# Re-ordering the input side of a hybrid attention layer: later x splits, earlier w_in pieces, roots behind the copies

**Profiler page.** One profiled execution on the slowest core, in us unless ns is written; L12 is line 12 of the kernel. 1 busy time (PEld: TensorE's weight loads), 2 busy tenths in 40 slices (PEclk: granted clock), 3 DMA queues, 4 the chain that ended last, 5 costly groups with the idle time before them and its releaser, 6 DMA issues. The chain is left out here.

```text
span 513.3 us, 9483 instructions; the slowest of 8 cores (509.2 to 513.3 us)
## 1 busy us (share of the span) xinstructions
PE 492.1 (96%) x3619; PEld 464.9 (91%) x3619; DVE 312.9 (61%) x593; ACT 246.1 (48%) x462; POOL 128.8 (25%) x280
## 2 busy tenths in 40 slices
PE   7987989999999999999998999999999999999996
PEld 7986979999999999999997897988998999899985
DVE  4587776686348663487767546365555555555553
ACT  3656743645326452456553443354545444544550
POOL 1466883471633532334404200000000000000000
PEclk9998999999999999999999999999999999999999
DMA  6964912211002110023220240266556666666622
GB/s 129 308 182 176 291 53 83 82 43 42 1 2 86 40 42 1 3 82 123 84 83 2 79 128 0 92 241 193 178 195 186 184 177 199 186 181 179 196 81 82
DMA packets 17757, 60.23 MB, mean 117 GB/s; under 512 B 2224, under 2 KB 2480, under 8 KB 17712
## 3 DMA queue, kind: packets, MB, share of 16 engines
q1 hardware_dynamic: 17712, 59.63, 37.5%
HBM read 58.57 MB, written 1.05 MB: 116 GB/s over the span
## 5 line engine op out<-in xcount | busy, mean ns | idle before, releaser
L1133 PE MATMUL proj_ps<-w_hi,xT_hi 128*128 128x256 f32 x456 | 134.1, 294 | 5.9 <-DVE w_lo L914 2.9
L1135 PE MATMUL proj_ps<-w_hi,xT_lo 128*128 128x256 f32 x456 | 129.9, 285 | 0.0
L1134 PE MATMUL proj_ps<-w_lo,xT_hi 128*128 128x256 f32 x456 | 129.8, 285 | 0.0
L1133 PEld LDWEIGHTS proj_ps<-w_hi,xT_hi 128*128 128x128 f32 x456 | 88.1, 193 | 7.7 <-issue 3.9
L1352 DVE TENSOR_TENSOR w_lo<-w_stage,w_hi 128x1024 fp32r<-128x1024 f32 x60 | 73.5, 1225 | 31.5 <-ACT w_hi L1329 31.5
L1134 PEld LDWEIGHTS proj_ps<-w_lo,xT_hi 128*128 128x128 f32 x456 | 88.3, 194 | 0.3
L1135 PEld LDWEIGHTS proj_ps<-w_hi,xT_lo 128*128 128x128 f32 x456 | 88.1, 193 | 0.0
L1329 ACT ACTIVATE w_hi<-w_stage 128x1024 fp32r<-128x1024 f32 x60 | 63.2, 1054 | 30.2 <-PE s_ps L1401 29.4
L1250 PE MATMUL up_ps<-xT_hi,w_hi 128*128 128x256 f32 (+1 forms) x272 | 76.6, 282 | 0.5 <-PEq L354 0.3
L1252 PE MATMUL up_ps<-xT_hi,w_lo 128*128 128x256 f32 (+1 forms) x272 | 76.5, 281 | 0.0
L1251 PE MATMUL up_ps<-xT_lo,w_hi 128*128 128x256 f32 (+1 forms) x272 | 76.5, 281 | 0.0
(11 more groups left out here) (143 smaller groups left out, 925.0 us busy)
## 6 DMA issues: line engine op xcount, KB each, us to landing
w_stage<-w_up_in SPq DMA_DIRECT2D x32, 512.0 KB, 4.1
w_stage<-w_down_in SPq DMA_DIRECT2D x32, 512.0 KB, 5.0
w_stage<-w_in_in SPq DMA_DIRECT2D x16, 512.0 KB, 4.6
w_stage<-w_out_in SPq DMA_DIRECT2D x8, 512.0 KB, 3.3
probs<-x_in SPq DMA_DIRECT2D x6, 512.0 KB, 8.8
mix<-x_in SPq DMA_DIRECT2D x4, 512.0 KB, 11.3
w_stage<-w_in_in SPq DMA_DIRECT2D x4, 256.0 KB, 7.6
v_b<-x_columns_in SPq DMA_DIRECT2D x2, 512.0 KB, 8.9
```

The costliest lines, as they stand in the source:

```text
L1133: nc.tensor.matmul(out, xT_hi[:, t, k, :], hi[:, :, k, :], start=(k == 0), stop=False)
L1134: nc.tensor.matmul(out, xT_hi[:, t, k, :], lo[:, :, k, :], start=False, stop=False)
L1135: ins = nc.tensor.matmul(out, xT_lo[:, t, k, :], hi[:, :, k, :], start=False, stop=(k == KT - 1))
```

**Timings so far.**

| quantity | value |
| --- | --- |
| time, median of 3 | 513.93 us |
| the profiled execution: its own time, its span | 515.11 us, 513.3 us |
| spans of the 8 cores | 509.2 to 513.3 us |
| TensorE matmul busy (3619 matmuls) | 492.1 us, 96% |
| VectorE, ScalarE, GpSimd busy | 312.9, 246.1, 128.8 us |
| TensorE idle behind VectorE's `w_lo` at L1133 | 2.9 us, once |
| GpSimd's scaling of w_in pieces, one | 1865 ns |
| matmuls between 40 and 50 us and between 80 and 90 us | 42, 89 |

**Task.**

```python
hn = rms_norm(h, attn_norm_gain[layer])
proj = hn @ w_in[layer]                      # q, k, v of both head groups
qa, ka, va, qb, kb, vb = jnp.split(proj, SPLITS, axis=-1)
qa = apply_partial_rope(rms_norm(qa, q_norm_a[layer]), cos, sin)   # ka, qb, kb likewise
...
oa, _ = banded_attention(qa, ka, va, WINDOW_A - 1, sinks_a[layer])  # window 128, 8 heads, 2 kv heads
ob = dilated_attention(qb, kb, vb)           # (128,1), (512,4), (2048,16), 8 heads
mix = jnp.concatenate([oa, ob], axis=-1)
h = h + mix @ w_out[layer]
hn = rms_norm(h, mlp_norm_gain[layer])
h = h + jnp.square(jax.nn.relu(hn @ w_up[layer])) @ w_down[layer]
```

**Patch.** The splits and sums of x tiles 5 to 10 stand two to three halves later. The sum of squares of tile 4 goes from VectorE to ScalarE. Pieces 4 and 5 stand ahead of the first norm, with "constants" behind that norm, and the reads of chunk 4 and the first two query chunks are interleaved with them. In the first unit the query norm, the first key norm and the scaling of pieces 6 and 7 stand one or two halves later. In the other units the root of the query norm and the turning of the third key group stand at the end of gap 8, behind the first scores. Piece 4 is loaded ahead of columns 5, piece 5 ahead of columns 6.

```diff
@@ -81,7 +81,7 @@
 X_LOADS = [("rows", j) for j in range(TURNED)] + [(k, j) for j in range(TURNED, TILES) for k in ("columns", "rows")]
 X_RING = 6
 
-SUMMED_DVE = (3, 4)
+SUMMED_DVE = (3,)
 SUMMED_ACT = tuple(j for j in range(TILES) if j not in SUMMED_DVE)
 
 
@@ -232,6 +232,10 @@
     return [("turn_qk", GROUP_AT[kind, u, t0], b)]
 
 
+
+LATE_READS = CHUNKS_A + Q_TILES
+
+
 def schedule():
 
 
@@ -247,26 +251,30 @@
     steps += [("piece", 0), ("piece", 1), rest, ("warm",), ("squares", 0), turn_x(1)[0], ("chunk", 0, 1)]
     steps += [("x_inv", 0), turn_x(1)[1], ("weigh", 2)]
     steps += [("chunk", 1, 0), ("read", 0), ("squares", 1)] + turn_x(2) + [("x_inv", 1), ("squares", 2), ("chunk", 1, 1)]
-    steps += [("squares", 3), ("read", 1), ("squares", 4)]
-    steps += [("chunk", 2, 0)] + turn_x(3) + [("x_inv", 2), ("weigh", 3), ("piece", 2), ("chunk", 2, 1), ("read", 2), ("x_inv", 3)]
-    steps += [("chunk", 3, 0)] + turn_x(4) + [("piece", 3), ("weigh", 4), ("chunk", 3, 1), ("read", 3)]
-    steps += [("chunk", 4, 0), ("x_split", 5), ("weigh", 5), ("constants",), ("chunk", 4, 1), ("read", 4), ("squares", 5)]
+    begin, rest = turn_x(3)
+    steps += [("squares", 3), ("chunk", 2, 0), begin, ("read", 1), rest, ("x_inv", 2), ("weigh", 3), ("chunk", 2, 1), ("piece", 2)]
+    begin, rest = turn_x(4)
+    steps += [("chunk", 3, 0), begin, ("read", 2), rest, ("squares", 4), ("weigh", 4), ("chunk", 3, 1), ("piece", 3), ("x_inv", 3)]
+    steps += [("chunk", 4, 0), ("read", 3), ("weigh", 5), ("chunk", 4, 1)]
     halves = 2 * CHUNKS_U
     gaps = [[[] for _ in range(halves)] for _ in range(UNITS)]
     for u in range(UNITS):
         g = gaps[u]
-        norms = {5 if u == 0 else 6: ("q", u, 0), 13: ("k_b", u, 0), 21: ("k_b", u, 4)}
+        norms = {6: ("q", u, 0), 15 if u == 0 else 13: ("k_b", u, 0), 21 + (u + 1 == UNITS): ("k_b", u, 4)}
         if u == 0:
-            for k, j in enumerate(range(TURNED + 1, TILES)):
-                g[2 * k + 2] += [("x_split", j), ("squares", j)]
-            g[0] += [("piece", 4), ("norm", 0), ("norm_root", 0)]
-            g[1] += [("piece", 5), ("norm", 1)]
-            g[2].append(("norm_root", 1))
-            for at, b in ((5, 4), (11, 5)):
+            for k, j in enumerate(range(TURNED, TILES)):
+                g[2 * k + 4].append(("x_split", j))
+                g[2 * k + 5].append(("squares", j))
+            g[0] += [("piece", 4), ("read", CHUNKS_A - 1), ("piece", 5)]
+            g[1] += [("norm", 0), ("constants",)]
+            g[2] += [("read", CHUNKS_A), ("norm_root", 0), ("norm", 1)]
+            g[3].append(("norm_root", 1))
+            g[4].insert(0, ("read", CHUNKS_A + 1))
+            for at, b in ((10, 4), (16, 5)):
                 g[at].append(("x_var", b))
-                g[at + 1].insert(0, ("x_root", b))
+                g[at + 1].append(("x_root", b))
                 g[at + 2].append(("x_end", b))
-            g[11] += [("weigh", 6), ("weigh", 7)]
+            g[13] += [("weigh", 6), ("weigh", 7)]
             g[9] += turn_group("k_a", 0, 0)
             g[11] += turn_group("k_a", 0, 3)
             g[14] += turn_group("q", 0, 0, 1)
@@ -276,15 +284,15 @@
             norms[1] = ("k_b", before, 8)
             g[1] += turn_group("k_b", before, 0)
             g[3] += turn_group("k_b", before, 4)
-            g[8] += turn_group("k_b", before, 8)
             g[0] += [("piece", 4 + 4 * u + b) for b in range(2)]
             g[12] += turn_group("q", u, 0, 1)
             beats = attention_beats(items(before, "b") + items(u, "a"))
             spread(g, 8, halves - 1, beats)
+            g[8] += turn_group("k_b", before, 8)
         for at, group in norms.items():
             g[at].insert(0, ("norm", GROUP_AT[group]))
             if u and at == 6:
-                g[8].insert(1, ("norm_root", GROUP_AT[group]))
+                g[8].append(("norm_root", GROUP_AT[group]))
             else:
                 g[at + 1].insert(0, ("norm_root", GROUP_AT[group]))
         if u + 1 < UNITS:
@@ -302,7 +310,7 @@
             g[24] += [("turn_m", t, 0) for t in range(Q_TILES)]
         for k in range(halves):
             c = CHUNKS_A + CHUNKS_U * u + k // 2
-            steps += [("chunk", c, k % 2)] + [("read", c)] * (k % 2) + g[k]
+            steps += [("chunk", c, k % 2)] + [("read", c)] * (k % 2 and c >= LATE_READS) + g[k]
 
 
     u = UNITS - 1
@@ -634,14 +642,12 @@
             load_x("rows", 3)
             load_x("rows", 4)
             load_w(3)
+            load_w(4)
             load_x("columns", 5)
-            load_w(4)
             sp.dma_start(head_rows[:], head_consts.to_broadcast([P, 4 * HD + HEADS_A])).then_inc(const_landed, 16)
             load_x("rows", 5)
-            load_x("columns", 6)
             load_w(5)
-            load_x("rows", 6)
-            for j in range(7, TILES):
+            for j in range(6, TILES):
                 load_x("columns", j)
                 load_x("rows", j)
             sp.dma_start(near[:], near_mask.bitcast(BF16)).then_inc(masks_landed, 16)
```

**Forecast.** The prediction took TensorE to bound the kernel and summed 0.9 us up to the query turning and 2.5 us from the second stall to a 3.4 us gain, giving 510.6 us, range 507.5 to 514.0 us.

**After the run.** Change in run time: -1.2%.

The kernel took 508.08 us (median of four executions: 507.30, 507.46, 508.70 and 526.37 us), against 514.11 us for the kernel before, run beside it. The 526.37 us, and one execution in each of two sets further down, came with half of the chip at a lower clock; they count in the medians but not in the ratios and the core spans, and without it the median here is 507.46 us. The ratio of the times is 0.9876, with a 95% interval of 0.9853 to 0.9899: faster by 1.2%, about 6 us.

A forecast was written before the change was run, and what follows sets the result against it.

The forecast's parts named there:

- The first stall moves: First unit: TensorE's 2.9 us wait for w_in piece 5 goes, but it waits about 5 us for GpSimd at the query turning.
- The gain up to that point: First unit, up to the turning of the queries: only 0.9 us gained (65.53 less 64.6).
- 2.5 us from the second stall: First unit, ahead of the first scores: the wait for VectorE's half of the turned queries truly goes, saving 2.5 us.
- The cancelling stretch: Slow-clock stretch behind the second stall, 70 to 80 us: its 1.6 us is not saved, since the new wait brings another.
- The re-ordering in gap 8 I take as a few tenths: Gap 8 of the later units: the new order was taken as worth a few tenths of a us either way.

**Why the prediction was right in its direction and off in its parts.**

The prediction was 510.6 us, a gain of 3.4 us, all of it in the first unit, with a range from 507.5 to 514.0 us. The kernel took 508.08 us against 514.11 us: faster as forecast, inside the range near its lower end, by a gain about 1.8 times the forecast one. Its parts did not come out as told. Where nothing else is said, the numbers below are medians over the eight cores of a trace, and TensorE's timeline is counted from the start of its first chunk of the projection.

**The main cause.** More than half of the gain is work of VectorE moved behind work that TensorE was waiting for, in the later units. With only the turning of the third key group put behind the first scores, units 1 and 2 took 60.23 us each instead of 61.32, and the last unit gained 1.10 us too: 3.3 us. With only the norm of the last unit's second key group put one half later, the stretch from the last unit to the first product of the MLP took 105.00 us instead of 106.55: 1.5 us. The root of the query norm, moved in the same gap, took 0.7 us back, so that the later units gave 4.1 us. The first unit's whole re-ordering, run alone, gave 1.8 us; on the slowest core, which sets the kernel's time, it gave 2.8 us (the slowest span is 510.2 us on average instead of 513.0 us).

**The first stall moves: right.** The prediction said that the 2.9 us wait for piece 5 of w_in goes and that TensorE then waits at the turning of the queries for GpSimd, whose chain keeps its 20.6 us. The trace shows a wait of 4.1 us there, for GpSimd, on all eight cores, where 5 us had been forecast. Cutting the chain by six operations moved the turning 3.1 us earlier, so the chain is indeed what holds it. The gain up to that point was put at 0.9 us and is 1.76 us, because the chain did not start when it had before: on core 7 it started at 28.84 us instead of 30.11, 1.3 us earlier. The split of x tile 5 and the constants no longer stand on VectorE ahead of the first norm. While GpSimd was scaling a w_in piece, one of the two took longer before: on core 7 the two operations of the constants took 1.98 us, against 0.29 us where they stand now; on core 1 they took 0.28 us, but the split took 2.66 us instead of 1.21, and the chain started at 29.86 us. So the slow constants are not the reason by themselves, and no run separated the moves. The Trainium skill, "GPSIMD Engine Reference", section "Specifications", says that GpSimd shares its SBUF interface with VectorE and that the two get in each other's way when VectorE reads two inputs or runs in a two-port mode. The rows agree with a slow-down beside GpSimd; no run here separated it.

**2.5 us from the second stall: the step that failed.** The prediction counted the 2.5 us wait ahead of the first scores as saved, and let the stretch at a lower clock behind the new wait cancel one of 1.6 us behind the old. The wait did go. But the time from the turning of the queries to the first scores was 6.99 us before and is 6.88 us after. Without either cost it is 4.6 us, as the run with the six rotary operations left out of the chain shows. Before, the rest was the wait (2.3 us on three cores) at the full clock. Now it is 20 to 22 matmuls, on the two cores next to the median, started every 0.213 us instead of every 0.119 us, some 2 us, at the lower of the two levels (1.2 GHz) that follows the 4.1 us wait. So on the median core this term was worth 0.1 us, not 2.5.

**The cancelling stretch existed on one core only.** Of the eight cores of the kernel before, only core 7, the slowest, from which the sum was read, had the lower clock behind its second stall (from the first scores to the unit's end it took 19.53 us, the others 18.0 to 18.4). The other seven had nothing there to trade against the new stretch. That is why the first unit gave 1.7 us on the median core, though 4.2 us on core 7 (78.34 to 74.12). The slowest core does set the kernel's time, but it is another one in each execution: the latest end of the first unit went from 78.34 us to 75.32 us, 3.0 us. Measured so, the first unit's price of 3.4 us was near, though its parts were not: more was gained up to the turning than the 0.9 us, and less behind it than the 2.5 us.

**"The re-ordering in gap 8 I take as a few tenths": about ten times too small.** This is the turning of the third key group and the root, both moved behind the first scores. It was 3 x 1.09 us, less 0.7 us that the root's move cost, in one unit. The wait view gave a sign of it, 0.5 us three times, one per unit, but counts only idle time ahead of a group and not the wait inside the pair of score products (0.43 us) nor all of the gap before it.

**The last unit's norm was not priced at all.** TensorE's wait of 1.4 us for the copy of turned probabilities was on every core, in a stretch that the prediction had not read. The copy stood 2.2 us behind VectorE's read of the values before and 0.7 us behind it with the norm moved.

On the median core the price in the first unit was too high (3.4 us for a gain of 1.7 us) and the one behind it was missing (4.1 us). The two errors partly cancelled, and that the time fell inside the range owes something to this luck.

**What to carry to other kernels.**

When several engines walk one list of steps, the order on the engine off the critical path is what to read: ask at each hand-over which work of VectorE, ScalarE or GpSimd stands ahead of the one operation that TensorE waits for, and put it behind. A cost of 1.1 us in a step that three units repeat was worth more here (3.3 us) than the 2.9 us stall, which only moved to where another engine's chain held TensorE for 4.1 us. Before a stretch at a lower clock enters a sum, read it on all cores, and ask what the slowest core has that the others have not. Cut both traces at the same instructions, since the table of waits showed less than half of such a loss (0.5 of 1.09 us).

**What the hardware showed that was not expected.**

Before the change, the wait ahead of the first scores was 0.8 to 2.6 us. Of the eight cores only one, with 2.46 us, went on at the lower clock (half of full speed, 1.2 GHz); the core with 2.6 us did not. Nor did the length of the wait alone decide it in the other traces with the old first unit: single cores went on at the lower clock after 1.7, 2.3, 2.6 and 2.7 us, and two with 2.6 us did not. After the 4.1 us wait of the changed kernel all eight did, for 10 to 25 matmuls. The length of this wait was the same on every core, the slow stretch behind it was not.

The same VectorE operation over the same shape, the squares of a key group (128x512), took 0.68 us at 265 us of the kernel before (core 0), while GpSimd was idle. On core 7 it took 2.16 us in the first unit before and 1.46 us after, while GpSimd was scaling a piece of w_in.
